# A shared expert's matmuls in three fp32r products instead of one fp32 product

## The edit

Gate/up of tiles 2 to 7, and down of all eight, become three fp32r products. Their high and low parts are made in the kernel: of `h2T` (ScalarE in the projection loop, VectorE one to two steps later, the last two tiles in the shared stage), of the shared weights (ScalarE at the end of the projection loop, VectorE in steps 0 and 1 of the shared stage), and of the turned hidden rows. Down of a tile comes one step later, routing of the last two tiles too, and the store of a finished tile. Weights of expert 1 and all down weights are asked for after the last shared gate/up, since their place in memory holds the parts.

```diff
@@ SyncE
             sp.wait_ge(s["xo_done"], 2 * NT)
-            for e in range(NGU):
-                load_gu(sp, e, e)
+            load_gu(sp, 0, 0)
+            gu_in(sp, 0, 0)
+            sp.wait_ge(s["sh_done"], NT)
+            load_gu(sp, 1, 1)
             for e in range(NDN):
                 load_dn(sp, e, e)
@@ TensorE, gate/up of tile i
+                if i < WHOLE:
+                    ...
+                else:
+                    pe.wait_ge(s["h2T_lo_ready"], i - WHOLE + 1)
+                    for k in range(KD):
+                        if i == WHOLE and k % 2 == 0:
+                            pe.wait_ge(s["sg_w_lo"], k // 2 + 1)
+                        for j, (xp, wp) in enumerate(((h2T_hi, wsg_hi), (h2T_hi, wsg_lo), (h2T_lo, wsg_hi))):
+                            mm = pe.matmul(ps[i % 2][:, :], xp[:, k, tile], wp[:, :, k, :], start=(k == 0 and j == 0), stop=(k == KD - 1 and j == 2))
@@ TensorE, down
-                if i >= 1:
-                    j = i - 1
...
+                if i >= 2:
+                    j = i - 2
+                    pe.wait_ge(s["shT_lo"], j + 1)
+                    pe.wait_ge(s["sd_w_lo"], KF)
...
+                            for p, (hp, wp) in enumerate(((sT_hi, wsd_hi), (sT_hi, wsd_lo), (sT_lo, wsd_hi))):
+                                mm = pe.matmul(ps[2 + n][:, :], hp[j % 2][:, P * k:P * k + P], wp[:, k, 512 * n:512 * n + 512],
+                                               start=(k == 0 and p == 0), stop=(k == KF - 1 and p == 2))
@@ ScalarE, projection loop
+                    if j >= WHOLE:
+                        act.wait_ge(s["xo_done"], 2 * (j + 1))
+                        act.wait_ge(s["h2T_evA"], j + 1)
+                        act.wait_ge(s["h2T_evD"], j + 1)
+                        act.activation(h2T_hi[:, :, P * j:P * j + P], h2T[:, :, P * j:P * j + P], ACT.Copy).then_inc(s["h2T_hi_ready"], 1)
+                if t == NT + 1:
+                    ...
+                    for i in range(4):
+                        act.activation(wsg_hi[:, :, 2 * i:2 * i + 2, :], wshgu_sb[:, :, 2 * i:2 * i + 2, :], ACT.Copy).then_inc(s["sg_w_hi"], 1)
+                if t == NT + 2:
+                    ...
+                    for k in range(KF):
+                        act.activation(wsd_hi[:, k, :], wshd_sb[:, k, :], ACT.Copy).then_inc(s["sd_w_hi"], 1)
                 if t >= 3:
                     (router's sigmoid)
@@ VectorE, projection loop, at the end of step i
+                if i >= WHOLE + 4:
+                    lower(i - 4)
@@ VectorE, shared stage, step t
                     hs2[t % 2] = ...
+                if t == 0:
+                    dve.wait_ge(s["sh_done"], WHOLE)
+                    for i in range(4):
+                        dve.wait_ge(s["sg_w_hi"], i + 1)
+                        dve.tensor_tensor(wsg_lo[:, :, 2 * i:2 * i + 2, :], wshgu_sb[:, :, 2 * i:2 * i + 2, :], wsg_hi[:, :, 2 * i:2 * i + 2, :],
+                                          ALU.subtract).then_inc(s["sg_w_lo"], 1)
+                if 1 <= t <= NT:
+                    j = t - 1
+                    dve.wait_ge(s["shT_hi"], j + 1)
+                    dve.wait_ge(s["r_done"], NT)
+                    dve.tensor_tensor(sT_lo[j % 2], ps[7][:, 0:F], sT_hi[j % 2], ALU.subtract).then_inc(s["shT_lo"], 1)
+                if t == 1:
+                    for k in range(KF):
+                        dve.wait_ge(s["sd_w_hi"], k + 1)
+                        dve.tensor_tensor(wsd_lo[:, k, :], wshd_sb[:, k, :], wsd_hi[:, k, :], ALU.subtract).then_inc(s["sd_w_lo"], 1)
+                if t in (2, 3):
+                    lower(NT - 4 + t)
-                if t < 2:
-                    route(dve, step, NT - 2 + t)
+                if t in (1, 2):
+                    route(dve, step, NT - 3 + t)
```

More of the change, by code:

```diff
@@ L38 @@
 PLACE_STEPS = 3
+WHOLE = 2
 PER_STEP = 22
@@ L173, in build @@
         idx_all = bias_t[:, 3328:3328 + MAXBLK + 8].bitcast(I32)
+        h2T_hi = parts("h2T_hi", 8192, 8192).rearrange("p (k t) -> p k t", k=KD)
+        h2T_lo = parts("h2T_lo", 16384, 8192).rearrange("p (k t) -> p k t", k=KD)
+        wsg_hi = parts("wsg_hi", 4096, 4096).rearrange("p (g k f) -> p g k f", g=2, k=KD)
+        wsg_lo = parts("wsg_lo", RING, 4096).rearrange("p (g k f) -> p g k f", g=2, k=KD)
+        wsd_hi = parts("wsd_hi", 32896, 2048).rearrange("p (k n) -> p k n", k=KF)
+        wsd_lo = parts("wsd_lo", RING + 4096, 2048).rearrange("p (k n) -> p k n", k=KF)
+        sT_hi = [parts(f"sT_hi{i}", 36992 + F * i, F) for i in range(2)]
+        sT_lo = [parts(f"sT_lo{i}", RING + 6144 + F * i, F) for i in range(2)]
         hs2 = [bias_t[:, 1536 + F * i:1536 + F * (i + 1)] for i in range(2)]
@@ L210, in build @@
             xo_done x2_ready h2_out h2_T h2T_evA h2T_evD r_done scores_ready
-            sh_done shs_ready shh_ready shT_done shT_ev shd_done acc_ready
+            sh_done shs_ready shh_ready shT_done shT_hi shT_lo h2T_hi_ready h2T_lo_ready sg_w_hi sg_w_lo sd_w_hi sd_w_lo shd_done acc_ready
             rt_step sel_ready sum_ready cum_done blk_done tab_ready
@@ L744, in _ @@
             sp.wait_ge(s["xo_done"], 2 * NT)
-            for e in range(NGU):
-                load_gu(sp, e, e)
+            load_gu(sp, 0, 0)
+            gu_in(sp, 0, 0)
+            sp.wait_ge(s["sh_done"], NT)
+            load_gu(sp, 1, 1)
             for e in range(NDN):
                 load_dn(sp, e, e)
-            for e in range(NGU):
-                gu_in(sp, e, e)
+            gu_in(sp, 1, 1)
             for e in range(NDN - 1):
@@ L958, in shared_gu @@
                     pe.wait_ge(s["shh_ready"], i - 1)
-                for k in range(KD):
-                    mm = pe.matmul(ps[i % 2][:, :], h2T[:, k, P * i:P * i + P], wshgu_sb[:, :, k, :], start=(k == 0), stop=(k == KD - 1))
+                tile = slice(P * i, P * i + P)
+                if i < WHOLE:
+                    for k in range(KD):
+                        mm = pe.matmul(ps[i % 2][:, :], h2T[:, k, tile], wshgu_sb[:, :, k, :], start=(k == 0), stop=(k == KD - 1))
+                else:
+                    pe.wait_ge(s["h2T_lo_ready"], i - WHOLE + 1)
+                    for k in range(KD):
+                        if i == WHOLE and k % 2 == 0:
+                            pe.wait_ge(s["sg_w_lo"], k // 2 + 1)
+                        for j, (xp, wp) in enumerate(((h2T_hi, wsg_hi), (h2T_hi, wsg_lo), (h2T_lo, wsg_hi))):
+                            mm = pe.matmul(ps[i % 2][:, :], xp[:, k, tile], wp[:, :, k, :], start=(k == 0 and j == 0), stop=(k == KD - 1 and j == 2))
                 mm.then_inc(s["sh_done"], 1)
@@ L996, in _ @@
                     mm.then_inc(s["r_done"], 1)
-            for i in range(NT + 1):
+            for i in range(NT + 2):
                 if 2 <= i < NT:
@@ L1011, in _ @@
                     pe.transpose(ps[5][0:1, P:2 * P], r_eb, ident).then_inc(s["blk_done"], 1)
+                if 1 <= i <= NT:
+                    j = i - 1
+                    pe.wait_ge(s["shh_ready"], j + 1)
+                    if j >= 1:
+                        pe.wait_ge(s["shT_lo"], j)
+                    for k in range(KF):
+                        mm = pe.transpose(ps[7][:, P * k:P * k + P], hs2[j % 2][:, P * k:P * k + P], ident)
+                    mm.then_inc(s["shT_done"], 1)
                 if 4 <= i < 4 + PLACE_STEPS:
@@ L1029, in _ @@
                         for k in range(KF):
-                            mm = pe.matmul(ps[2 + n][:, :], hsT2[j % 2][:, P * k:P * k + P], wshd_sb[:, k, 512 * n:512 * n + 512],
-                                           start=(k == 0), stop=(k == KF - 1))
+                            for p, (hp, wp) in enumerate(((sT_hi, wsd_hi), (sT_hi, wsd_lo), (sT_lo, wsd_hi))):
+                                mm = pe.matmul(ps[2 + n][:, :], hp[j % 2][:, P * k:P * k + P], wp[:, k, 512 * n:512 * n + 512],
+                                               start=(k == 0 and p == 0), stop=(k == KF - 1 and p == 2))
                         mm.then_inc(s["shd_done"], 1)
@@ L1190, in _ @@
                     act.activation(h2T[:, 0:4, P * j:P * j + P], ps[4][:, :].rearrange("p (k t) -> p k t", k=4), ACT.Copy).then_inc(s["h2T_evA"], 1)
+                    if j >= WHOLE:
[4 more added lines that the diff above has]
+                if t == NT + 1:
+                    act.wait_ge(s["xo_done"], 2 * NT)
+                    act.wait_ge(s["misc_in"], 80)
+                    for i in range(4):
+                        act.activation(wsg_hi[:, :, 2 * i:2 * i + 2, :], wshgu_sb[:, :, 2 * i:2 * i + 2, :], ACT.Copy).then_inc(s["sg_w_hi"], 1)
+                if t == NT + 2:
+                    act.wait_ge(s["x2_ready"], 2 * NT)
+                    for k in range(KF):
+                        act.activation(wsd_hi[:, k, :], wshd_sb[:, k, :], ACT.Copy).then_inc(s["sd_w_hi"], 1)
                 if t >= 3:
@@ L1209, in _ @@
                         act.wait_ge(s["shd_done"], 2 * (j - 1))
```

(17 more changed lines are left out.)

## The program it belongs to

```python
def moe_ffn(h, w_router, router_bias, w_gate, w_up, w_down, w_sh_gate, w_sh_up, w_sh_down):
    ...
    scores = jax.nn.sigmoid((hf @ w_router).astype(jnp.float32))
    ...
    _, idx = lax.top_k(masked, TOP_K)
    ...
    shared = (jax.nn.silu(hf @ w_sh_gate) * (hf @ w_sh_up)) @ w_sh_down
    return (routed + shared).reshape(b, s, d)
```

## Baseline

| | |
|---|---|
| median of 3 runs | 1825.48 us (1824.44 to 1826.91) |
| the profiled execution | 1828.08 us, its span 1826.2 us |
| PE busy | 1765.9 us, 97% |
| DVE busy | 1036.1 us, 57% |
| ACT busy | 710.3 us, 39% |
| shared stage, first silu to the start of the first routed gate/up | 780.21 us to 873.35 us of the span |
| PE, DVE, ACT busy from 776 to 820 us | 39.56, 24.48, 4.20 of 44 us |
| PE, DVE, ACT busy from 820 to 870 us | 46.42, 40.58, 7.24 of 50 us |

### Profiler output for the unedited kernel

How to read it: one execution, slowest core, us unless ns; L and a number is a source line. 1 busy time by engine, 2 the same in 40 slices (tenths; PEclk the granted TensorE clock), 3 DMA queues, 4 the chain that set the end, 5 groups by cost and what they waited for, 6 DMA issues and landing times.

```text
span 1826.2 us, 28779 instructions
## 1 busy us (share of the span) xinstructions
PE 1765.9 (97%) x7611; PEld 1245.7 (68%) x7612; DVE 1036.1 (57%) x1854; ACT 710.3 (39%) x1240; POOL 269.1 (15%) x210
## 2 busy tenths in 40 slices
PE   6999988999999999989999999999999999999998
PEld 5788865687888745544676767676776767676675
DVE  5388668685422215557645657555555555576553
ACT  5212338613411012211435555444444454455442
POOL 0000000000000000000122232233222222222222
PEclk9999989999999999999999999999999999999999
DMA  4211111011131131502678999967787798889972
GB/s 159 93 47 47 41 30 41 7 53 35 52 138 53 44 130 70 214 34 92 213 252 255 306 305 370 344 210 269 229 313 246 255 306 264 277 310 354 349 248 45
DMA packets 99223, 324.21 MB, mean 178 GB/s; under 512 B 15392, under 2 KB 48288, under 8 KB 74208
## 3 DMA queue, kind: packets, MB, share of 16 engines
q1 hardware_dynamic: 69104, 242.94, 35.0%
q0 software_dynamic: 28048, 73.20, 16.9%
q10 hardware_dynamic: 2016, 7.34, 1.0%
HBM read 299.02 MB, written 56.89 MB: 195 GB/s over the span
## 4 chain that ended last, share of the span: by engine, by line
PE 86%; DMA 6%; DVE 3%; ACT 2%; issue 1%; SPq 0%; ACTq 0%; DVEq 0%
PE ps L414 25%; PE ps L431 15%; PE ps L942 14%; PE ps L971 6%; DMA main<-w_up 5%; PE ps L855 5%; PE ps L886 5%; PE ps L401 4%; PE ps L868 2%; PE ps L960 2%; PE ps L1030 1%; PE ps L421 1%; PE ps L366 1%; ACT probs L539 1%; PE ps L378 1%
## 5 line engine op out<-in xcount | busy, mean ns | idle before, releaser
L431 PE MATMUL ps<-main,rest 128*128 x736 | 331.2, 593 | 0.6 <-ACT rest L558 0.6
L459 DVE TENSOR_TENSOR w_lo<-main,w_hi (+1 forms) x256 | 296.5, 1217 | 26.3 <-ACT w_hi L453 26.3
L414 PE MATMUL ps<-w_hi,x_hi 128*128 (+1 forms) x752 | 302.3, 402 | 4.5 <-DVE x_lo L685 3.6
L414 PE MATMUL ps<-w_hi,x_lo 128*128 (+1 forms) x752 | 295.5, 393 | 0.0
L414 PE MATMUL ps<-w_lo,x_hi 128*128 (+1 forms) x752 | 294.9, 392 | 0.0
L453 ACT ACTIVATE w_hi<-main (+1 forms) x256 | 256.9, 1060 | 38.9 <-SPq L299 38.4
L431 PEld LDWEIGHTS ps<-main,rest 128*128 128x128 f32 x736 | 132.7, 190 | 132.8 <-issue 132.8
L694 DVE SCALAR_TENSOR_TENSOR rest<-rest,ps 128x256 f32<-128x256 f32 x93 | 61.7, 664 | 201.0 <-ACT rest L578 200.0
L414 PEld LDWEIGHTS ps<-w_hi,x_hi 128*128 128x128 f32 x752 | 142.2, 189 | 33.5 <-issue 6.6
L685 DVE TENSOR_TENSOR x_lo<-ps,x_hi 128x512 fp32r<-128x512 f32 x188 | 121.0, 685 | 74.4 <-ACT x_hi L554 74.4
L414 PEld LDWEIGHTS ps<-w_hi,x_lo 128*128 128x128 f32 x752 | 142.0, 189 | 30.3
(11 more groups left out here) (249 smaller groups left out, 2461.2 us busy)
## 6 DMA issues: line engine op xcount, KB each, us to landing
main<-w_gate SPq DMA_DIRECT2D x64, 1024.0 KB, 6.8
main<-w_up SPq DMA_DIRECT2D x64, 1024.0 KB, 9.4
main<-w_down SPq DMA_DIRECT2D x64, 1024.0 KB, 11.7
g_raw<-w_in SPq DMA_DIRECT2D x16, 512.0 KB, 3.8
x_first<-x SPq DMA_DIRECT2D x8, 512.0 KB, 7.6
ag_raw<-w_in SPq DMA_DIRECT2D x8, 512.0 KB, 7.2
wo_sb<-w_o SPq DMA_DIRECT2D x1, 4096.0 KB, 15.5
main<-x SPq DMA_DIRECT2D x8, 512.0 KB, 3.4
```

The lines of the kernel that those rows point to most:

```text
L414: mm = pe.matmul(ps[2 + par][:, :], xp[:, cols], gu_cols(wp, e, k), start=(k == 0 and i == 0), stop=(k == KD - 1 and i == 2))
L431: mm = pe.matmul(ps[4 + n][:, :], hsT2[par][:, P * k:P * k + P], dn_cols(e, k, n), start=(k == 0), stop=(k == KF - 1))
L459: dve.tensor_tensor(w_lo[:, bass.ds((e % 2) * GU + j * PIECE, PIECE)], raw_gu[:, bass.ds((e % NGU) * GU + j * PIECE, PIECE)], w_hi[:, bass ...
```

## Timing with the edit

Slower: a run takes 0.69% more time than it did.

The changed kernel took 1840.82 us (median of 4 runs, 1839.29 to 1843.12) against 1825.48 us for the kernel before (median of 3, 1824.44 to 1826.91). The measured ratio is 1.0069, 95% interval 1.005 to 1.0088; the two medians alone would give 1.0084, inside that interval. One more execution of the kernel before took 3032.9 us, and ratios use fast runs alone. The changed kernel is slower by somewhat under 1%, clear of noise, and by more than was forecast. The profiled executions have spans of 1826.2 and 1837.5 us, 11.3 us apart; what follows accounts for those 11.3 us.

The account below looks back on a forecast made before the run. The prediction took VectorE's serial list, nearly in balance with TensorE, to bound the shared stage, so TensorE's saving became mostly waiting. A 5 us later silu, with nothing regained, gave 1825.5 + 5 = 1830.5 us, range 1821 to 1837.

Parts of the forecast that it names:

- TensorE's saving: Shared stage: cheaper gate/up of six tiles and down of eight save together about 16 us, mostly turned into waiting for VectorE.
- The work added to VectorE in the stage: Shared stage: low parts of weights, two `lower` and eight small subtractions add 12 us to VectorE's serial list.
- the 4.35 us that the forecast read for four low parts of a weight: Rate of w_lo, four pieces, used to put the gate/up weights' low parts at about 4.4 us and down's at 2.2.
- gains back nothing: Shared stage: after silu starts near 785, 5 us later, VectorE recovers none of that delay.
- The delay ahead of the stage: Before the first shared silu: VectorE's later copy and ScalarE's added pieces make silu start near 785, 5 us later.
- the first routed gate/up starts "about 5 us" later "in all": Behind the shared stage: the last low parts and sums delay the first routed gate/up by about 5 us in all.
- the expert loop is unchanged and moves along: Routed experts' loop: keeps its time and only shifts with its later start, adding nothing to the 5 us.
- The strongest way to the other side: ScalarE's pieces fit idle time, VectorE's 12 us its waits; stage ends some 6 us earlier, 1819.5 us; faster had chance 0.25.

## Afterwards

### Why the prediction was wrong

The forecast was 1830.5 us, slower than the kernel before by 5 us, with a range up to 1837; measured were 1840.82 us. The direction was right and the size was not. In the profiled executions the changed kernel is 11.3 us longer: its first silu of the shared expert comes 6.3 us later, the shared stage takes 2.9 us less, and the stretch from the last shared silu to the first routed silu takes 7.9 us more. The forecast's sum had the first of these, and the last one not.

**The main cause is that last stretch, 28.3 us instead of 20.4.** Its longest chain has no compute engine in it: the diff moved 6 MB of weight loads to behind the last shared gate/up, and the last two stores, which the first routed silu waits for, stand behind them. With three of the 6 MB put behind the stores and nothing else changed, the stretch took 24.6 us. In a kernel where the pieces ahead of the stage and VectorE's sum of tile 6 had been moved out of the way as well, the same edit brought it from 28.0 to 22.7 us and the kernel from 1.0045 to 1.001 times the kernel before.

**TensorE's saving, put at 16 us and held to be lost in waiting: right in what came of it, and half right in how.** A gate/up fell from 6.94 to 5.6 us and a down from 3.7 to 2.8 at full clock, about 15 us in all. The shared stage as a whole became only 2.9 us shorter (77.2 instead of 80.1 us from its first to its last silu), since VectorE, busy 13.97 of 14 us while it makes the pairs, sets the pace there. With the fp32r products replaced by one float32 product and everything else kept, the stage took 79.9 us, so the faster matmuls were worth about 2.7 us. With VectorE's subtractions left out instead, it took 69.95 us. The work added to VectorE in the stage, put at 12 us, took 12.7 (4.60 and 2.34 for the weights' low parts, 2.4 for two tiles of `h2T`, eight times 0.41); the 4.35 us that the forecast read for four low parts of a weight are only their share of the chain, the timeline of VectorE has 4.62. But TensorE's idle time in the stage grew by only 4.4 us, from 5.1 to 9.5: more of the saving went into running the rest at the lower clock (mean granted clock 0.88 instead of 0.98), which the forecast did not have. It had also said "gains back nothing"; it was 2.9 us.

**The delay ahead of the stage, put at 5 us: right.** The first shared silu came 6.3 us later, since the rounding on ScalarE and the subtractions on VectorE stood between the router's sigmoid, the routing, the last norm and the last transpose. The same pieces moved into idle time of their engines brought the silu back to 780.14 us (780.21 before the change) and the kernel from 0.69% to 0.35% above the kernel before.

**The steps that failed are the two about what comes behind the stage: that the first routed gate/up starts "about 5 us" later "in all", and that "the expert loop is unchanged and moves along".** The routed gate/up started 9.2 us later (882.50 instead of 873.35 us), and its silu, which the forecast let follow by itself, 11.3 us later. The rest of the loop did keep its time (945.5 us from its first silu to the end in both). The loads were not in the sum at all: six megabytes of weights (expert 1's gate and up, four down weights) went from 752 us, where the DMA engines had little else to do (their mean share from 740 to 780 us is 0.25 in the changed kernel, and was 0.61 before), to behind the last shared gate/up. Ahead of the experts' silu stand two stores that ScalarE waits for, since their rows lie where the next expert's high parts go, and these stores go out on the queue that the weights fill. In the changed kernel the chain between the two silus is 19.78 us of a down weight's load and then 4.68 us of a store.

What shows that it is the bytes ahead of the stores and not the moment at which they are asked for: asked for 6 us earlier, with the weights still ahead of it, the last store landed no earlier (the silu at 891.94 us instead of 891.97); asked for 10 us earlier, counted from the last shared silu, it took 14.53 us. In six of the kernels, the changed one among them, the distance between the two silus was 27.8 to 28.3 us whatever else was moved.

What the stores met has two parts, the order on the queue and the engines shared by all queues. On SyncE's queue, 6.7 and 12.4 us after the first of the 6 MB had been asked for, the two stores took 18.9 and 14.5 us; asked for from ScalarE's queue at the same distances, 12.6 and 10.7 us; before the change, with nothing ahead, 3.4 and 2.9 us. So leaving the queue won 4 to 6 us, and 8 to 9 us of delay stayed, while all DMA engines were busy with the same loads. In "DMA: Bandwidth & Descriptors", section "Queues, rings and completion order", the Trainium skill states that SyncE and ScalarE each own one row of rings, that on each DMA engine the descriptors of a ring are consumed in order, and that an engine goes round between the rows that have work. By that rule a store on the weights' own queue waits for them and one on the other queue takes turns with them, and the traces agree in both halves. The same page of the Trainium skill, section "Issuing engines are not separate DMA queues", says that DMAs run on the same 16 engines and interleave whichever engine started them, so that starting them from several engines saves only the time of starting them. For the bandwidth the traces agree: 408 GB/s over 21 us with the stores on SyncE's queue, 403 with them on ScalarE's. For one small DMA behind large ones the measured 4 to 6 us are more than that, and the measurement decides.

**Down one step later had a price, too, that the forecast had only hinted at, and it lies under the other.** Down of tile 7 had to wait 4.63 us for the sum of tile 6, which stood behind 4.62 us of the first expert's low parts in VectorE's list, and then ran in part at the lower clock. With the sum first, in a kernel whose stores went out on ScalarE's queue, the ratio fell from 1.0074 to 1.0037. This chain alone takes 24.6 us from the last shared silu to the end of the routed gate/up, so of the 7.9 us only 3.7 go when the loads alone are taken out of the way (24.6 us), and 5.6 when the sum stands first as well (22.7 us). In the changed kernel as measured, the 28 us of loads and stores hide this term. What makes up the last 2.3 us (22.7 instead of 20.4) no run here shows.

**The strongest way to the other side**, pieces that fit into idle time and a kernel of 1819.5 us, did not come even when ScalarE's pieces, and VectorE's ahead of the stage, were placed there: in the three kernels that did so the stage's last silu came 1.5 to 2.5 us earlier than before the change, not 6, and in two of them all 6 MB of loads still stood ahead of the stores.

### What to carry to other kernels

When a buffer's memory is taken for something else, follow the load that used to fill it early: find where it now starts, what idle DMA time it left and what it stands ahead of on its queue. A DMA that an engine waits for should not be asked for behind megabytes that nobody needs yet; asking for it earlier does not help while they are ahead of it, fewer bytes ahead do. And extra work on an engine that is idle on average still costs time where it stands in a chain through that engine: the same pieces held up the first shared silu by 6.3 us in one place and not at all in another. When a term is taken away and little comes of it, look for a second chain beneath the first: here 28.3 us of loads and stores lay over 24.6 us of matmuls and sums.

### What the runs showed of the hardware

- The last two stores, 512 KB each, took 3.4 and 2.9 us from issue to landing before the change. Behind weight loads they took longer, by how many bytes stood ahead and on which queue (time asked for, counted from the first of the loads; then from issue to landing):

| ahead of the stores | asked for 6.7 and 12.4 us after the first load | asked for 11.1 and some 16 us after it |
|---|---|---|
| 6 MB on the same queue | 18.9 and 14.5 us | 14.5 and 10.5 us |
| 6 MB on the other queue | 12.6 and 10.7 us | 9.5 and 8.2 us |
| 3 MB on the same queue | 11.4 and 7.2 us | 6.8 and 3.4 us |

- A stage in which TensorE gets less to do can be granted a lower clock. From 824 to 838 us the mean granted clock was 1.00 before and 0.76 after, with 13.53 and 11.63 us busy of 14. What the lower level costs: in the changed kernel a routed gate/up of 24 products took 5.48 us at 2.4 GHz, and the one at 894.26 us, shortly behind 4.9 us of idle time, 7.43 us, part of it at 1.2 GHz. In "TensorE: Matmul & The Clock Gate", section "What's actually happening", the Trainium skill says that the throttled state is the default and activity releases it. The rows agree in kind: down of tile 7, behind 4.63 us of idle time, began with products 0.43 us apart (875.23, 875.65, 876.08) and ended with 0.23 us (877.61, 877.84, 878.08).
- The first routed gate/up shows the same from run to run: 5.7 us in the changed kernel (882.50 to 888.22), 7.38 us in the run with the stores on ScalarE's queue. There the wait of 3.7 us for the stores was gone, and the clock alone took 1.7 us of it back.
